# A two-layer mixer and feed-forward network on eight cores: moving unit 0's shifted copies, the spreading of the convolution taps, the convolution's scaling and the last weights

### Which function is being tuned?

```python
for l in range(DEPTH):
    h = rms_norm(x, pre_mix_norm[l])
    z = jnp.einsum('bsd,de->bse', h, w_in[l])
    (c_val, c_gate, p_in, s_u, s_v, q, kc, vc, ks, vs, kw, vw, g) = jnp.split(z, splits, axis=-1)
    y_conv = conv_group(c_val, c_gate, ...)   # causal depthwise convolution, 31 taps, 256 channels; layer norm; silu
    y_pool = pool_group(p_in, ...)            # running means over 2, 4, 8, 16 tokens, a small matmul
    y_sgu = sgu_group(s_u, s_v, ...)          # gated token mixing in chunks of 128
    y_nsa = nsa_group(q, kc, vc, ks, ...)     # attention: compressed, selected and window branches
    mix = jnp.concatenate([y_conv, y_pool, y_sgu, y_nsa], axis=-1)
    x = x + rms_norm(jnp.einsum('bse,ed->bsd', mix, w_out[l]), post_mix_norm[l])
    h = rms_norm(x, pre_ffn_norm[l])
    f = jnp.square(jax.nn.relu(jnp.einsum('bsd,df->bsf', h, ffn_w1[l])))
    x = x + rms_norm(jnp.einsum('bsf,fd->bsd', f, ffn_w2[l]), post_ffn_norm[l])

# conv_group
h = a * jax.nn.sigmoid(gate)
h = lax.conv_general_dilated(h, w[:, None, :], ..., feature_group_count=c) + b
return jax.nn.silu(layer_norm(h, ln_g, ln_b))
```

### What was edited?

In unit 0 SyncE issues all 16 copies of channel half 0 (8 of them were ScalarE's), the load of `bc` goes ahead of them, and the four loads of unit 1's x (512 KB each) go behind the copies of both halves, where they stood between the halves. The squares, the guess and the scaling of unit 1's norm move by some steps into unit 0's attention, and the head of unit 1 begins at planned step 11 where it was step 8. The 8 multiplications that spread the taps go from GpSimd to VectorE: in unit 0 four behind each gated half, in layer 1 at steps 66 to 87 of unit 3. The convolution's scaling goes from steps 8, 13, 20, 24 to the middle of the attention steps in units other than the first of a layer (32, 40 or 48, and 5, 12 and 16 later). The last four w2 weights of the last unit are loaded into `wpk` and `hn` at steps 30 to 66 of its attention; before, they went into `wm` behind the output projection.

```diff
--- before.py
+++ after.py
@@ -130,7 +130,6 @@
 N1_SQ = (2, 6, 11, 15)
 N1_GUESS = 19
 N1_SCALE = (24, 27, 29, 31)
-CONV_AT = (8, 13, 20, 24)
 
 
 def steps_of(g):
@@ -147,6 +146,13 @@
 
 STEPS = [steps_of(g) for g in range(NG)]
 FIRST = [sum(len(STEPS[v % NG]) for v in range(u)) for u in range(NU + 1)]
+
+
+def conv_at(u):
+
+    n = len(STEPS[u % NG]) // 2 if u % NG else 8
+    return n, n + 5, n + 12, n + 16
+
 
 LAST = [{(s[0], s[1]): n for n, s in enumerate(st)} for st in STEPS]
 
@@ -201,7 +207,7 @@
             rows += [(("sgu", 0), 0.9), (("sgu", 1), 0.9)]
         if n in turns:
             rows.append((None, 2.2))
-        if 0 < u < NU - 1 and n - 1 in N1_SQ or u and n == CONV_AT[2]:
+        if 0 < u < NU - 1 and n - 1 in N1_SQ or u and n == conv_at(u)[2]:
             rows.append((None, 1.0))
     rows += [(("ct", 0), 0.6), (None, 4.0), (("ot", 0), 0.6), (None, 1.0)]
     for n in range(8):
@@ -231,7 +237,7 @@
 def joined(p):
 
     q = MIX[1].begin
-    knots = [(0.0, mt(0, "s", 8)), (q["B1", 0], mt(0, "s", 32)), (q["feat", 4], mt(0, "out", 2)), (q["feat", 5], mt(0, "out", 7, 2)),
+    knots = [(0.0, mt(0, "s", 11)), (q["B1", 0], mt(0, "s", 32)), (q["feat", 4], mt(0, "out", 2)), (q["feat", 5], mt(0, "out", 7, 2)),
              (q["hid", 0], 0.88), (1.0, 1.88)]
     for (p0, t0), (p1, t1) in zip(knots, knots[1:]):
         if p <= p1:
@@ -268,7 +274,7 @@
         return xt(v, k)
     if v == NU - 2:
         return v + 2.17 + 0.025 * k
-    return v + 2 + ((0.28, 0.3, 0.335, 0.35) if (v + 2) % NG == 0 else (0.325, 0.345, 0.37, 0.395))[k]
+    return v + 2 + ((0.29, 0.3, 0.39, 0.42) if (v + 2) % NG == 0 else (0.325, 0.345, 0.37, 0.395))[k]
 
 
 def fp(v, name, k, share):
@@ -428,6 +434,7 @@
         post_in = [dma_signal(f"post_in{n}") for n in range(2)]
         wm_in = [dma_signal(f"wm_in{n}") for n in range(NWM)]
         fm_in = [dma_signal(f"fm_in{n}") for n in range(6)]
+        last_in = [dma_signal(f"last_in{n}") for n in range(4)]
         ws_in = [dma_signal(f"ws_in{n}") for n in range(NWS)]
         xm_in = [dma_signal(f"xm_in{n}") for n in range(4)]
         xf_in = [dma_signal(f"xf_in{n}") for n in range(4)]
@@ -504,7 +511,7 @@
         pool_pc = signal("pool_pc")
         pool_ln = signal("pool_ln")
         pool_step = signal("pool_step")
-        pool_taps = signal("pool_taps")
+        dve_taps = signal("dve_taps")
 
         def relu_out(v, n):
 
@@ -550,15 +557,23 @@
 
         def ffn_slot(v, k):
 
-            return wm[:, k - 28, :] if v == NU - 1 and k >= 28 else ws[:, (32 * v + k) % NWS, :]
+            if v < NU - 1 or k < 28:
+                return ws[:, (32 * v + k) % NWS, :]
+            spare = wpk[:].rearrange("p g a m -> p (g a m)") if k < 30 else hn[:].rearrange("p i d -> p (i d)")
+            return spare[:, 2048 * (k % 2):2048 * (k % 2) + 2048]
 
         def ffn_slot_in(v, k):
-            return wm_in[k - 28] if v == NU - 1 and k >= 28 else ws_in[(32 * v + k) % NWS]
+            return last_in[k - 28] if v == NU - 1 and k >= 28 else ws_in[(32 * v + k) % NWS]
+
+        def early_copies(u, ch):
+
+            return u == 0 and ch == 0
 
         def wait_shifted(q, u, ch):
 
             q.wait_ge(*gcopy[ch].at(u))
-            q.wait_ge(*(gcopy_p if u else gcopy_a)[ch].at(u))
+            if not early_copies(u, ch):
+                q.wait_ge(*(gcopy_p if u else gcopy_a)[ch].at(u))
 
         def wait_copy(q, u, ch):
 
@@ -599,14 +614,15 @@
 
                     for ch in range(2):
                         yield mt(u, "feat", 2 * ch + 1, 3)
+                        if u == 0 and ch == 0:
+                            dma(out=bc[:].rearrange("p a c -> p (a c)"), in_=P["chan"][0].partition_broadcast(128)).then_inc(*bc_in.inc(0))
                         wait_copy(q, u, ch)
                         for s in range(4):
-                            for b in range(2):
+                            for b in range(4 if early_copies(u, ch) else 2):
                                 dma(out=G[32 * s:32 * s + 32, 4 * ch + b, :], in_=gP[32 * b:32 * b + 32, ch, s % 2, s // 2:s // 2 + 270]).then_inc(*gcopy[ch].inc(u))
-                        if u == 0 and ch == 0:
-                            dma(out=bc[:].rearrange("p a c -> p (a c)"), in_=P["chan"][0].partition_broadcast(128)).then_inc(*bc_in.inc(0))
-                            for i in range(4):
-                                load_x(1, i, "n1")
+                    if u == 0:
+                        for i in range(4):
+                            load_x(1, i, "n1")
                     if 0 < u < NU - 1:
                         yield mt(u, "cq", 0)
                         for i in range(4):
@@ -616,7 +632,7 @@
                         for w in range(2):
                             dma(out=gpost[:, w, :], in_=P["post"][0, w].partition_broadcast(128)).then_inc(*post_in[w].inc(0))
                     if u == NG - 1:
-                        yield mt(u, "s", CONV_AT[1], 6)
+                        yield mt(u, "s", conv_at(u)[1], 6)
                         q.wait_ge(*dve_vtok.at(NG - 1, 3))
                         q.wait_ge(*dve_conv.at(NG - 1, "z"))
                         dma(out=bc[:].rearrange("p a c -> p (a c)"), in_=P["chan"][1].partition_broadcast(128)).then_inc(*bc_in.inc(1))
@@ -709,19 +725,15 @@
                 uu, kk = user(u, k)
                 return mt(uu, *PIECES[kk], 1)
 
+            def load_taps(l):
+
+                dma(out=taps[:].rearrange("p b a s -> p (b a s)"), in_=P["conv_pk"][l]).then_inc(*conv_in.inc(l))
+
             def layer(l):
 
-                dma(out=taps[:].rearrange("p b a s -> p (b a s)"), in_=P["conv_pk"][l]).then_inc(*conv_in.inc(l))
                 dma(out=poolw[:].rearrange("p c m -> p (c m)"), in_=P["pool_wd"][l]).then_inc(*wpk_in.inc())
                 dma(out=sguwT[:].rearrange("p h t -> p (h t)"), in_=P["sgu_wT"][l]).then_inc(*wpk_in.inc())
                 dma(out=sgub, in_=P["sgu_b"][l:l + 1]).then_inc(*wpk_in.inc(l))
-
-            def spread_taps(l, b):
-
-                q.wait_ge(*conv_in.at(l))
-                q.wait_ge(*lane_in.at())
-                G_.tensor_tensor(wpk[:, b].rearrange("p a (s c) -> p a s c", s=2), taps[:, b].unsqueeze(3).to_broadcast([128, 8, 2, 32]),
-                                 lane[:].unsqueeze(1).unsqueeze(1).to_broadcast([128, 8, 2, 32]), op=ALU.mult).then_inc(*pool_taps.inc(l, b))
 
             def mask_gating(l):
                 q.wait_ge(*wpk_in.at(l))
@@ -748,19 +760,18 @@
                 q.wait_ge(*xm_in[0].at("n1", 0))
                 for k in range(NWM):
                     load_wm(0, k)
+                dma(out=lane[:], in_=C["c_lane"]).then_inc(*lane_in.inc())
+                load_taps(0)
                 for k in range(4, 10):
                     load_wm(0, k)
                 dma(out=peT[:].rearrange("p l k -> p (l k)"), in_=P["cmp_pe"].rearrange("p l k -> p (l k)")).then_inc(*param_in.inc())
                 dma(out=w2kv[:], in_=P["cmp_w2"]).then_inc(*param_in.inc("all"))
-                dma(out=lane[:], in_=C["c_lane"]).then_inc(*lane_in.inc())
                 layer(0)
                 q.wait_ge(*dve_const.at("zeros"))
                 dma(out=vcmp[:, 64:97], in_=C["c_overlap"]).then_inc(*mask_in.inc())
                 dma(out=kslc[64:96, :], in_=C["c_ebig"]).then_inc(*mask_in.inc())
                 dma(out=tri[:].rearrange("p a t -> p (a t)"), in_=C["c_tri"]).then_inc(*mask_in.inc())
                 dma(out=selB[:].rearrange("p i j -> p (i j)"), in_=C["c_sel"]).then_inc(*mask_in.inc("all"))
-                for b in range(8):
-                    spread_taps(0, b)
                 yield from together(*[work(u) for u in range(NU)])
 
             def work(u):
@@ -771,12 +782,11 @@
                 todo += [("pc", h, mt(u, "cq", h, 3)) for h in range(4)]
                 todo += [("v", 0, mt(u, "B", 3, 4))] + [("conv", 0, mt(u, "sgu", 1, 2))]
                 if u < NU - 1:
-                    todo.append(("n1", 0, nt(u + 1, N1_GUESS, 2) if u else mt(0, "cp", 3, 4)))
+                    todo.append(("n1", 0, nt(u + 1, N1_GUESS, 2) if u else mt(0, "s", 2, 4)))
                 if g == 0:
                     todo.append(("sguw", u // NG, mt(u, "conv", 0, 1)))
                 if u == NG:
                     todo.append(("wpk", 0, mt(u - 1, "sgu", 1, 1)))
-                    todo += [("taps", b, mt(u - 1, "s", 8 + 4 * b, 2)) for b in range(8)]
                 for what, k, t in sorted(todo, key=lambda e: e[2]):
                     yield t
                     if what == "load":
@@ -789,9 +799,9 @@
                     elif what == "wpk":
                         q.wait_ge(*pe_conv.at(u - 1, 1))
                         q.wait_ge(*pe_sgu.at(u - 1, 1))
+                        q.wait_ge(*dve_taps.at(0, 7))
+                        load_taps(1)
                         layer(1)
-                    elif what == "taps":
-                        spread_taps(1, k)
                     elif what == "sguw":
```

(52 more changed lines are left out.)

### What does the profiler show before the change?

The page is one execution under the profiler, slowest core; times in us unless marked ns, Lnnn a source line. Parts: engine busy times, 40 slices in busy tenths (PEclk is TensorE's granted clock), DMA queues, the critical chain, the costliest instruction groups (busy, mean ns, idle before and its releaser), DMA issues.

```text
span 1649.9 us, 32729 instructions; the slowest of 8 cores (1635.6 to 1649.9 us)
## 1 busy us (share of the span) xinstructions
PE 1544.8 (94%) x10800; PEld 780.6 (47%) x10800; DVE 831.7 (50%) x1737; ACT 795.9 (48%) x1634; POOL 399.9 (24%) x910
## 2 busy tenths in 40 slices
PE   5568999999999998999999999999999999999988
PEld 3344455454555454544444545544455444554433
DVE  5366762458514685145664378244861458413612
ACT  3345364534753556643354345643375444754312
POOL 3333121143101532014221152114220152001210
PEclk9769999999999998999999999999999999999999
DMA  9768869899969998588998999989997888957993
GB/s 163 172 132 169 179 109 213 157 177 181 216 125 181 188 168 227 94 156 161 181 199 200 173 185 207 219 147 162 203 195 156 163 153 157 230 90 159 194 192 93
DMA packets 90548, 281.63 MB, mean 171 GB/s; under 512 B 14320, under 2 KB 21488, under 8 KB 90384
## 3 DMA queue, kind: packets, MB, share of 16 engines
q0 software_dynamic: 58560, 189.70, 70.2%
q1 hardware_dynamic: 30768, 89.53, 15.8%
q10 hardware_dynamic: 1056, 0.31, 0.1%
HBM read 429.24 MB, written 33.55 MB: 280 GB/s over the span
## 4 chain that ended last, share of the span: by engine, by line
PE 77%; DVE 7%; issue 5%; DMA 5%; ACT 4%; POOL 1%; SPq 1%; DVEq 0%; ACTq 0%; POOLq 0%
PE ps L1175 24%; PE ps L1158 20%; PE ps L906 6%; PE ps L1116 6%; PE ps L886 5%; PE ps L1050 4%; PE ps L1070 3%; DMA ws<-ffn_w 3%; PE ps L997 2%; PE ps L1048 2%; DMA RG<-gT 1%; PE ps L870 1%; DVE fT L1937 1%; PE ps L1124 1%; PE ps L1052 1%
## 5 line engine op out<-in xcount | busy, mean ns | idle before, releaser
L1158 PE MATMUL ps<-hT,ws 128*128 128x512 bf16 x2048 | 516.5, 384 | 5.2 <-DMA ws<-ffn_w 4.9
L1175 PE MATMUL ps<-ws,fT 128*128 128x512 bf16 x1984 | 505.3, 379 | 1.3 <-ACT ps L1434 0.8
L829 POOL DMA_DIRECT2D ws<-ffn_w x252 | 137.1, 544 | 868.0 <-PE ps L1175 471.5
L1341 ACT ACTIVATE PT<-ps 128x512 bf16<-128x512 f32 (+3 forms) x544 | 262.2, 493 | 125.1 <-PE ps L1070 103.8
L1158 PEld LDWEIGHTS ps<-hT,ws 128*128 128x128 bf16 x2048 | 176.4, 98 | 180.2 <-issue 21.7
L1175 PEld LDWEIGHTS ps<-ws,fT 128*128 128x128 bf16 x1984 | 173.7, 98 | 154.8 <-issue 3.0
L1420 ACT ACTIVATE yb<-ps 128x512 f32<-128x512 f32 x200 | 119.3, 597 | 189.0 <-PE ps L1158 177.0
L1937 DVE TENSOR_TENSOR fT<-yb 128x512 bf16<-128x512 f32 x200 | 139.4, 709 | 116.7 <-ACT yb L1420 116.1
L1070 PE MATMUL ps<-vaug,PT 128*128 128x65 bf16 x1648 | 139.8, 195 | 14.8 <-DVE RG L1850 14.6
L1070 PEld LDWEIGHTS ps<-vaug,PT 128*128 128x128 bf16 x1648 | 107.8, 99 | 78.4 <-issue 22.4
L906 PE MATMUL ps<-hT,wm 128*128 128x512 bf16 x504 | 117.7, 380 | 5.6 <-DVE qx L1694 4.1
(11 more groups left out here) (279 smaller groups left out, 1980.5 us busy)
## 6 DMA issues: line engine op xcount, KB each, us to landing
ws<-ffn_w POOLq DMA_DIRECT2D x252, 512.0 KB, 9.7
xm<-x SPq DMA_DIRECT2D x32, 512.0 KB, 9.2
x_d<-xm SPq DMA_DIRECT2D x32, 512.0 KB, 7.4
xf<-x_d SPq DMA_DIRECT2D x32, 512.0 KB, 18.8
xm<-x_d SPq DMA_DIRECT2D x32, 512.0 KB, 11.2
wm<-w_feat POOLq DMA_DIRECT2D x28, 512.0 KB, 9.5
wm<-w_out POOLq DMA_DIRECT2D x28, 512.0 KB, 15.8
x_d<-xf SPq DMA_DIRECT2D x16, 512.0 KB, 9.1
```

Of the source, the lines that this page charges most:

```text
L829: dma(out=ffn_slot(v, k), in_=src).then_inc(*ffn_slot_in(v, k).inc("ffn", v, k))
L1158: t = T.matmul(ps[:, 4 + n % 4, :], lhsT=w, rhs=hT2[:, c, :], start=(c == 0), stop=(c == 7))
L1175: t = T.matmul(ps[:, 4 + ti, :], lhsT=fT[:, s8 * 4 + c, ti * 128:(ti + 1) * 128], rhs=slot[:, c * 512:(c + 1) * 512], start=(s8 == 0 and c ...
L1341: A.activation(out=PT[:, N % NPT, 0:ncol], in_=ps[:, n % 2, 0:ncol], func=AF.Exp, scale=SCALE).then_inc(*act_p.inc(N))
```

### What were the times without the change?

| | before |
|---|---|
| time, median of 3 runs | 1647.61 us (1646.91 to 1649.94) |
| profiled execution | 1650.99 us; slowest core's span 1649.9 us |
| spans of the 8 cores | 1635.6 to 1649.9 us |
| PE / DVE / ACT / POOL busy | 1544.8 (94%) / 831.7 (50%) / 795.9 (48%) / 399.9 us (24%) |
| mean granted TensorE clock, slowest core | 0.977 |
| chain that ended last | PE 77%, DVE 7%, issue 5%, DMA 5%, ACT 4% |

### Faster or slower?

Run time went down by 0.97%.

The changed kernel took 1634.93 us (median of 4 runs, 1632.82 to 1635.5), the kernel before 1648.78 us in runs beside it (4 runs, 1646.91 to 1653.88). The ratio is 0.9903, 95% interval 0.9884 to 0.9921: about 1% faster, and within 0.6 us of the predicted 1635.5 us. The profiled execution took 1634.68 us, its slowest core (core 0) spans 1633.6 us, and the eight cores lie between 1622.2 and 1633.6 us. Some executions of these kernels run one whole die slower, whatever the kernel, and the medians, ratios and means from here on leave them out.

The account below looks back on a forecast made before the run. PE was busy 94% of the span, so only idle or slowed PE could be won: 1647.6 - 4 - 6 - 3 = 1634.6, with 1 us allowed for disturbance. It predicted 1635.5 us, range 1626 to 1645.

Parts of the forecast that it names:

- the opening: Unit 0's start: x loads behind the copies nearly close PE's 10.4 us wait; after two paybacks, 4 us won.
- the middle: Waits for head outputs, 14.6 us in all: moving the convolution's scaling frees six units of it; 6 us won.
- the end: Between 1535 and 1600 us, four weight loads leave for a stretch with spare DMA; 3 us won.
- The late norm: Unit 0's attention: four squares of about 1.2 us delay first steps, some 3 us showing; unit 1's head starts three steps later.
- The 10.4 us wait for the copies: Opening: PE waits for half 1's copies, issued behind four x loads; with the loads behind them it should nearly close.
- The third term: Opening: 8 spreading operations in VectorE's list ahead of the query copy cost some 4 us, at about half GpSimd's time each.

### Why the number was right and its terms were not

The prediction had 4 us won in the opening, 6 us in the middle and 3 us at the end, and said 1635.5 us; 1634.93 us was measured. The terms missed in both directions and the misses cancelled: that the sum came so close is luck.

**The main cause of the gain is that GpSimd no longer spreads the second layer's taps beside VectorE in unit 3's attention.** The kernel before with that part alone ran at 0.9951 of its time (0.9927 to 0.9976), some 8 us, and 9.3 us earlier at the end of that stage; the full change shows 9.4 us there. In that run the spreading also stands at later steps; with GpSimd at those steps it was not run, so that the overlap is the cause rests on the timelines. Where the two engines overlapped, VectorE operations of 0.69 us took 3.05 and 2.08 us, the head outputs behind them came late, PE waited 6.9 us where it waits 1.9 us without, and after a window in which PE was busy 0.88 of 5 us it ran the next 5 us at a granted clock of 0.50 (1.2 GHz). The Trainium skill's page "SBUF — State Buffer" (section "Who interferes with whom") says that the port pair which VectorE and GpSimd share is an exclusive lock, and that a VectorE instruction with two SBUF inputs contends with a GpSimd instruction that reads SBUF, so that one of the two is blocked until the other is done. The trace agrees within 0.3 us: 0.69 us and two spreading operations of 2.07 us together make 2.76 us, where 3.05 us was measured, and with one of 1.06 us 1.75 us, where it was 2.08 us. Besides, VectorE does one in 0.68 us, GpSimd in 1.04 us.

**The middle (6 us forecast).** The prediction put the 14.6 us of waits for head outputs down to the convolution's scaling and the feed-forward's squares ahead of them in VectorE's list, and gave the gain to six units by the scaling's new place. The scaling moved alone left the time where it was (ratio 0.9992, 0.9968 to 1.0017) and took 3.0 us from the mean core (plus or minus 1.5), 2.3 us of it in unit 3 and no more than about 1 us in any other unit. It was ahead of the first head output of unit 3, where the wait fell from 4.2 to 1.2 us, but the next wait grew from 2.7 to 5.4 us behind a VectorE operation that took 4.46 us beside GpSimd's spreading. The waits over the span did not shrink in the full change either (14.4 us), as the 5.9 us saved in unit 3 came back in unit 0 (8.0 us where it was 2.0 on core 0); with unit 1's norm put back they are 8.8 us. The step failed because the row says which output PE waited for, and not what held that output up; the stretched operations stood in the timeline of unit 3 in the trace before. The prediction saw the taps' move only as a cost in unit 0.

**The opening (4 us forecast to be won, 8 us lost on the mean core at unit 1's head).** Two steps failed.
- The late norm was priced at some 3 us. It cost 10.2 us: from unit 0's attention to unit 1's transposes it is 19.9 us on each of the eight cores where it was 9.6. With the norm alone put back, the changed kernel took 1622.46 us in place of 1634.93. Some 4.5 us of it is what the 3 us stood for, PE's waits for ScalarE, which has the squares among the attention's exponentials (6.0 us on core 3, 1.5 us with the norm put back). The price that was missed, 4.9 us on the same core, is the chain behind the squares: they hold back VectorE's first guess of the norm's inverse square root, the guess holds back the Newton steps by which GpSimd refines it, those the Newton steps of the convolution's norm behind them in the same list, those VectorE's scaling, and that the first head output, for which PE waits 7.5 us with no work of unit 1 to fill it.
- The 10.4 us wait for the copies was taken for the kernel's. The page shows the slowest core, which is often the one that had this wait: the eight cores waited 4.7, 3.3, 10.4, 0, 0, 11.0, 10.2 and 4.3 us. On the mean core the start of the convolution stays (62.8 us before, 62.5 us after, over several executions). What the new opening gives is that no core is late, and the slowest core ends 4.3 us behind the mean, not 8.9. The order of the transfers is needed for it: with it put back in the changed kernel, every core starts late (69.4 to 73.1 us) and the time is 1640.64 us.

The third term held: VectorE's 8 spreading operations were to cost some 4 us. The query copy came 4.0 us later and the feature after it 3.9 us, but the one after that only about 1 us, since PE had waited there for a copy of ScalarE before, so that little of it reached the time.

**The end (3 us forecast).** Right in mechanism and too small: 6.4 us in the full change, 7.4 us when only the last four w2 weights were loaded early, some 1.3 us of both being noise of that stretch, as kernels that change nothing there show 1.1 to 1.5 us (ratio 0.9977, 0.9951 to 1.0003, so the slowest core's time by itself is not clear; the mean core is 5.1 us shorter, plus or minus 1.4). The term was held to 3 us by the 4.9 us of recorded waits of one core. The stretch was bound by the weight stream as a whole: on core 3 PE took 3.61 us for a tile and waited up to 1.91 us for the next, and with four loads taken out it did not wait for weights at all.

**Not in the prediction:** the last additions of unit 2's feed-forward, which the change also moves, to later places in unit 4 (the last two of the four by most). Alone they gave 0.9979 (0.9963 to 0.9995), 2.5 us at that place. In the full change the same place shows 3.9 us; the other 1.4 us was not isolated.

The sum of the steps on the mean core: +10.2 (late norm) - 9.4 (taps, unit 3) - 3.9 (unit 4) - 6.4 (end) = -9.5 us, and about 4.6 us more by the slowest core lying nearer to the mean (8.9 against 4.3 us). That is -14.1 us, against -13.85 us between the medians. Over all runs the mean core fell by 8.8 us. The four parts alone took 3.0, 9.5, 5.1 and 3.1 us from it, 20.7 us together, and the change with the norm put back 19.8 us, so the late norm is the one part that works against the rest.

### What carries over to other kernels?

Price a move by the in-order lists behind it: follow what waits for the moved operation on every engine, up to the first thing that PE has no filler for, and not by the moved operations' own length. Look at a wait on all cores before it is counted: here a wait of 10.4 us on the slowest core was worth some 4.6 us, by which that core came nearer to the mean. Where a short operation has a length of several times its usual one in the timeline, see what the neighbour engine runs at that moment; moving the neighbour's work may gain more than moving work out of the delayed list.

### What did the runs show of the hardware?

The two engines' overlap was dearer than expected: one VectorE operation went from 0.69 to 3.05 us beside two spreading operations of GpSimd, and 8 spreading operations within some 30 us of attention cost that stage 9.3 us, part of it by the lower clock that followed the waits. The two operations that took 3.05 and 2.08 us were recorded as starting 0.4 and 0.5 us before the spreading beside them, and both ended 0.55 us after it; a third, beside three spreading operations, took 4.46 us. The wait at the convolution came in two kinds: in one execution of the kernel before, five cores started it at 59.4 to 64.2 us and three at 70.8 to 72.2 us, with four 512 KB loads issued between two sets of small copies. In the run with the old order of transfers and a second set that became ready 1.6 us later, all eight cores were late (69.4 to 73.1 us). What decides between the two within the transfer queues was not isolated.
